# One diffusion-backbone step: expert results stored by GpSimd's indirect transfers, the last vectors loaded inside the expert loop, scores computed ahead of the turning

## Chip, cores and metric

The kernel runs on one core of a Trainium2 chip. The metric is the device time of one execution in microseconds (us), less is better; a time without other words is the median of the runs shown. The profile is one execution taken by the hardware profiler, its times counted from the first instruction.

## What is computed

One layer over 128 context tokens and 512 latent tokens of width 1024: a modulation by a condition, one input projection, three mixers side by side (neighbourhood attention, a bidirectional RG-LRU, a bidirectional Hyena), an output projection with a norm, and a mixture of experts with a second norm. The change touches the end of the mixers and, above all, the mixture of experts:

```python
def hier_moe(u, wg, bg, we, be, w_gate, w_up, w_down):
    g_idx = jnp.argmax(g_logits, axis=-1)                      # one of 4 groups
    top_p, top_i = lax.top_k(jax.nn.softmax(e_sel, axis=-1), TOP_K)   # two of its 4 experts
    ...
    h = jax.nn.silu(jnp.einsum('bld,edf->blef', u, w_gate)) * jnp.einsum('bld,edf->blef', u, w_up)
    return jnp.einsum('blef,ble,efd->bld', h, combine, w_down)
```

Each of the 640 tokens goes to two of 16 experts, which makes 1280 rows of 1024 floats (4 KB each). Around it stands `x = layer_norm(ALPHA * x + gate * f(...))`, with ALPHA = 2^0.25.

## The kernel before

The kernel is one hand-written program with a stream for each engine: SP issues most loads, ACT (ScalarE) and POOL (GpSimd) issue some, and semaphores order everything. Nothing is scheduled by a compiler; an instruction runs when those ahead of it on its engine have been issued and its waits are met.

**Projection** (PE lines L1547 and L1548). Twenty-two blocks of output columns; the weights come in eleven pieces of 1 MB (`w_in_piece`, L562) into two buffers. Behind each piece SP issues `clears` (L538): 512 KB of zeros into one tile of `y_scr`, the scratch in HBM that later takes the experts' results. Ten tiles of the 26 are cleared: those behind the 16 expert tiles.

**Hyena, second modulation, attention.** PE turns the sequence forward (`forward`, L1598) and back (`inverse`, L1646) twice (order o = 0, 1). Between these products it works through 16 blocks of the second modulation, `mod2(b)` (L1383), each of which needs a 1 MB block of weights from SP (L570, three buffers). DVE adds the results up in `mod2_rows(q)` (L2312). After the last inverse product DVE writes `HYT`, PE turns it into `MT` layout (L1675), ACT copies both channel halves out of PSUM (L1129 to L1131), and the attention loop over p = 4 to 19 starts: `scores` on PE (L1688, L1691), bias and maximum on DVE (L2382), exponential on ACT (L1169), `ptrans` on PE (L1701). Two products that nobody reads, `attn_dense` (L1732), stand between these.

**Experts.** A tile n = 0 to 15 is one expert with up to 128 rows. POOL gathers its token rows from `u_scr` by an indirect transfer over a list of token numbers (`token_rows`, L867); a lane without a token has a number beyond the bound and is skipped. PE transposes the rows (L1861), makes gate and up (L1874), turns the hidden rows (L1915) and makes down (L1928). ACT and DVE copy the two halves of the result to `yy` (L1288 and L2658), and ACT then waits for DVE's copy and issues the store of all 128 rows to `y_scr` (`rows_store`, L1294), ahead of its own next copy of hidden rows (L1281). `yy` has two buffers; a tile may write one only when the store of two tiles earlier has landed (`y_st`). SP loads gate and up weights, 2 MB an expert; ACT issues most of the down weights, 1 MB an expert.

**Overflow.** Tokens beyond 128 of one expert go to steps of three units of 32 lanes. The number of steps is read from memory on each engine (on POOL at L876) and a loop runs over them. In each step POOL copies a column of the token lists (L880), gathers the token rows of the step after it (L867), and PE, after the step's gate and up (L1887), transposes these rows (L1861) before it goes on to the step's down product (L1903). The last step's rows are used from SBUF, not from `y_scr`.

**End.** POOL waits until the stores have landed (L886 and L887) and gathers, for each of five groups of 128 tokens, the two rows of every token from `y_scr` (L900, ten transfers). SP loads four vectors, spread over 128 partitions, which the last norm needs (`second_norm`, L660 and L662, 512 KB each): it issues them after the overflow loop. PE adds up the rows by diagonal weights (L1985 for the rows of the last overflow step, L1993 for the gathered rows), DVE and ACT make the norm (L2732 to L2760, L1369 to L1373), and the result goes out.

Of the kernel before, what the change touches and what calls it, by code (L numbers as in the profile page):

```python
# [9 lines left out]
P = 128  # L10
D = 1024
KT = D // P
NCTX, NLAT = 128, 512
# [55 lines left out]
def build(nc, t):  # L69
# [8 lines left out]
    with ctx:  # L78
# [58 lines left out]
        tokens = ctx.enter_context(nc.sbuf_tensor("tokens", [P, LISTS], I32))  # L137
        tokens_ov = ctx.enter_context(nc.sbuf_tensor("tokens_ov", [P, 1], I32))
# [336 lines left out]
        k_st = sem("k_st")  # L475
# [59 lines left out]
        def _(eng):  # L535
# [64 lines left out]
            eng.wait_ge(yz_st, 16 * (NTILES - NE + TT - 1))  # L600
# [52 lines left out]
            eng.wait_ge(k_st, 48)  # L653
# [3 lines left out]
            def second_norm():  # L657

                for dst, name in ((l2g, "ln2_g"), (l2b, "ln2_b")):
                    eng.dma_start(dst, t[name].partition_broadcast(P)).then_inc(ld_g1, 16)  # L660
                for c in range(2):
                    eng.dma_start(g2b[:, c, :], mod_scr[c, 3 * D:4 * D].partition_broadcast(P)).then_inc(ld_g1, 16)  # L662
# [11 lines left out]
            eng.wait_ge(slots_rdy, 2)  # L674
# [30 lines left out]
            second_norm()  # L705
            eng.wait_ge(y_st[0], eng.snap(ns * 16 + 16 * (NE // 2)))
# [10 lines left out]
        def _(eng):  # L717
# [151 lines left out]

            for n in range(NE + 1):  # L870
# [4 lines left out]
            eng.wait_ge(slots_rdy, 2)  # L875
# [10 lines left out]
            eng.wait_ge(y_st[0], eng.snap(ns * 16 + 16 * (NE // 2 - 1)))  # L886
# [3 lines left out]
            eng.wait_ge(yz_st, 16 * (NTILES - NE + TT - 1))  # L890
            eng.wait_ge(slots_rdy, 3)
# [16 lines left out]
        def _(eng):  # L908
# [188 lines left out]
            eng.dma_start(t["new_k"], NK).then_inc(k_st, 16)  # L1097
            eng.wait_ge(v_ev, TT)
            eng.dma_start(t["new_v"], VT[:, 0, :]).then_inc(k_st, 16)
            eng.wait_ge(rg_fin, 1)  # L1100
            eng.dma_start(t["new_state"], hstate).then_inc(k_st, 16)
# [25 lines left out]
            for c in range(2):  # L1127
                eng.wait_ge(hyo_mm, c + 1)
                step(S.activation(MT[:, 6 + c, NCTX:NCTX + 256], B[4 + c][:, 0:256], ACT.Copy))  # L1129
                step(S.activation(MT[:, 6 + c, NCTX + 256:NTOK][:, ::-1], B[4 + c][:, 256:512], ACT.Copy))  # L1130
                S.activation(MT[:, 6 + c, 0:NCTX], B[6 + c][:, 0:NCTX], ACT.Copy).then_inc(hyo_ev, 2)  # L1131
                after(hyo_ev, 2)
# [1768 lines left out]
```

## Time and profile before

| what | value |
|---|---|
| median of 3 runs | 644.03 us (641.41 to 644.16) |
| the profiled execution's own time | 643.71 us |
| its span from first to last instruction | 641.8 us |
| PE busy | 607.4 us, 95% of the span |
| PE's share of the chain that ended last | 80% |
| DMA's share of that chain | 8% |
| moved by DMA | 157.84 MB, 246 GB/s on average |

The profile has a page and a trace that can be asked by line, by stretch of time and by wait. "Busy" is the time in which an engine's instructions ran; the chain that ended last is followed back from the last instruction, at each step to what released it, and is therefore the list of what the time depends on. For a DMA the profile gives the time from its issue to its landing.

### The profile page before, as it was taken

The page shows a single profiled execution, that of the slowest core. Times are in us where ns is not written, and L with a number is a line of the kernel's source. Part 1 is how long each engine was busy: PE and PEld are TensorE (multiplying, and loading weights), DVE is VectorE, ACT ScalarE, POOL GpSimd, SP SyncE. Part 2 cuts the span into 40 slices and gives each one's busy share as a digit, 9 for nine tenths or more (in the row PEclk, how much of TensorE's full clock was granted, in tenths as well). Part 3 has the DMA queues.
Part 4 walks back from the last instruction along what each step waited for, and adds up shares of the span by engine and source line. Part 5 has one row for each costly group of instructions (what it writes and reads, how often), then busy time and mean ns, then how long its engine had stood idle before and what let it go on. Part 6 is the DMA issues. An engine that isn't in the chain of part 4 may idle for free.

```text
span 641.8 us, 9281 instructions
## 1 busy us (share of the span) xinstructions
PE 607.4 (95%) x3346; PEld 455.4 (71%) x3346; DVE 438.7 (68%) x746; ACT 306.4 (48%) x506; POOL 177.2 (28%) x143
## 2 busy tenths in 40 slices
PE   6899999999999989999999999989999999999974
PEld 2237899999999966567888888656676767765332
DVE  3967776834993664456662698979989788671196
ACT  2659122334435533006895333916656566552334
POOL 1002333345561307050694071321101011000331
PEclk9999999999999999999999999999999999999988
DMA  8982843433431279853980824968999999999987
GB/s 293 363 285 111 285 125 103 132 132 125 138 100 65 91 271 345 304 197 89 315 272 6 293 71 165 320 232 324 370 394 405 393 368 411 410 371 404 342 285 131
DMA packets 39424, 157.84 MB, mean 246 GB/s; under 512 B 5999, under 2 KB 15599, under 8 KB 26834
## 3 DMA queue, kind: packets, MB, share of 16 engines
q1 hardware_dynamic: 25944, 109.64, 47.9%
q10 hardware_dynamic: 8026, 31.99, 13.0%
q0 software_dynamic: 5408, 15.61, 8.3%
q8 instruction: 27, 0.44, 0.3%
q14 instruction: 19, 0.16, 0.1%
HBM read 140.79 MB, written 22.97 MB: 255 GB/s over the span
## 4 chain that ended last, share of the span: by engine, by line
PE 80%; DMA 8%; DVE 5%; ACT 3%; issue 2%; POOL 1%; ACTq 0%; DVEq 0%; POOLq 0%
PE bank L1874 14%; PE bank L1547 12%; PE bank L1548 12%; PE bank L1928 9%; PE bank L1746 9%; PE bank L1718 3%; PE bank L1383 2%; PE bank L1993 2%; PE bank L1646 2%; PE bank L1861 2%; DMA arena<-in_w_mod 2%; PE bank L1450 2%; PE bank L1598 2%; PE bank L1701 2%; DMA u_scr<-arena 1%
## 5 line engine op out<-in xcount | busy, mean ns | idle before, releaser
L744 POOL TENSOR_TENSOR w_low<-arena,w_high 128x1024 fp32r<-128x1024 f32 x22 | 54.2, 2464 | 147.4 <-ACT w_high L938 147.4
L2512 DVE TENSOR_TENSOR gate_up_low<-arena,gate_up_high 128x1024 fp32r<-128x1024 f32 x64 | 75.3, 1221 | 20.7 <-ACT gate_up_high L1218 17.8
L938 ACT ACTIVATE w_high<-arena 128x1024 fp32r<-128x1024 f32 x22 | 23.2, 1058 | 86.9 <-PE bank L1548 85.2
L1218 ACT ACTIVATE gate_up_high<-arena 128x1024 fp32r<-128x1024 f32 x64 | 63.8, 1054 | 0.0
L1928 PE MATMUL bank<-arena 128*128 128x512 f32 x128 | 57.7, 593 | 0.6 <-ACT arena L1281 0.6
L1547 PE MATMUL bank<-u_high,w_high 128*128 128x320 f32 x176 | 56.3, 320 | 1.4 <-DVE u_low L2134 1.2
L867 POOL DMA_INDIRECT arena<-u_scr,tokens x17 | 17.2, 1011 | 137.2 <-PE bank L1861 128.3
L1548 PE MATMUL bank<-u_high,w_low 128*128 128x320 f32 x176 | 54.4, 309 | 0.0
L1547 PE MATMUL bank<-u_low,w_high 128*128 128x320 f32 x176 | 54.4, 309 | 0.0
L1548 PE MATMUL bank<-u_low,w_high 128*128 128x320 f32 x176 | 54.4, 309 | 0.0
L1548 PE MATMUL bank<-u_high,w_high 128*128 128x320 f32 x176 | 54.4, 309 | 0.0
L1547 PE MATMUL bank<-u_high,w_low 128*128 128x320 f32 x176 | 54.4, 309 | 0.0
L1874 PE MATMUL bank<-gate_up_high,xt_high 128*128 128x512 f32 x128 | 51.3, 401 | 1.4 <-DVE xt_low L2644 1.4
L1874 PE MATMUL bank<-gate_up_high,xt_low 128*128 128x512 f32 x128 | 50.0, 390 | 0.0
L1874 PE MATMUL bank<-gate_up_low,xt_high 128*128 128x512 f32 x128 | 50.0, 390 | 0.0
L1928 PEld LDWEIGHTS bank<-arena 128*128 128x128 f32 x128 | 23.2, 190 | 23.8 <-issue 23.0
L1547 PEld LDWEIGHTS bank<-u_high,w_high 128*128 128x128 f32 x176 | 33.1, 188 | 2.8 <-DVE u_low L2134 2.6
L1548 PEld LDWEIGHTS bank<-u_high,w_high 128*128 128x128 f32 x176 | 33.1, 188 | 0.2 <-issue 0.2
L1548 PEld LDWEIGHTS bank<-u_low,w_high 128*128 128x128 f32 x176 | 33.0, 188 | 0.0
L1548 PEld LDWEIGHTS bank<-u_high,w_low 128*128 128x128 f32 x176 | 33.0, 188 | 0.0
L1547 PEld LDWEIGHTS bank<-u_low,w_high 128*128 128x128 f32 x176 | 33.0, 188 | 0.0
L1547 PEld LDWEIGHTS bank<-u_high,w_low 128*128 128x128 f32 x176 | 33.0, 188 | 0.0
(433 smaller groups left out, 1370.8 us busy)
## 6 DMA issues: line engine op xcount, KB each, us to landing
arena<-in_moe_w_gu SPq DMA_DIRECT2D x38, 1024.0 KB, 9.1
arena<-in_w_mod SPq DMA_DIRECT2D x24, 1024.0 KB, 7.1
arena<-in_moe_w_down ACTq DMA_DIRECT2D x13, 1024.0 KB, 10.5
arena<-in_w_in SPq DMA_DIRECT2D x11, 1024.0 KB, 5.9
y_scr<-arena ACTq DMA_DIRECT2D x16, 512.0 KB, 6.9
arena<-in_moe_w_down SPq DMA_DIRECT2D x6, 1024.0 KB, 6.8
arena<-in_x SPq DMA_DIRECT2D x10, 512.0 KB, 8.1
y_scr<-arena SPq DMA_DIRECT2D x10, 512.0 KB, 6.9
```

The costliest lines, as they stand in the source:

```text
L744: G.tensor_tensor(WL[s_][:, :, w], ring[s_][:, :, w], WH[m % 2].bitcast(F), ALU.subtract).then_inc(wl_rdy, 1)
L867: eng.indirect_dma_start(xg[j], None, u_scr, bass.IndirectOffsetOnAxis(ap=which, axis=0), bounds_check=NTOK - 1, oob_is_err=False).then_in ...
L938: S.activation(WH[m % 2], ring[(m // 2) % 2][:, :, (m % 2) * P:(m % 2 + 1) * P], ACT.Copy).then_inc(wh_rdy, 1)
L1218: S.activation(WGH[j][c], raw_gu[s][:, c, :, :], ACT.Copy).then_inc(wgh_rdy, 1)
L1383: last = mm(bank[32 * g:32 * g + 32, :], cond32[k], w[:, 512 * g:512 * (g + 1)], start=(k == 0), stop=(k == KT - 1))
L1547: mm(B[1 + m % 2][:, 0:HALF], w, u[k][:, HALF:NTOK], start=first, stop=end)
L1548: last = mm(B[3 + m % 2][:, 0:HALF], w, u[k][:, 0:HALF], start=first, stop=end)
L1718: last = mm(B[6][:, hd], PTs[p % 2][:, j, a * P:(a + 1) * P], v, start=(a == 0), stop=(a == len(vs) - 1))
L1746: last = mm(B[2 * (i % 2) + b][:, :], x[j][:, k, :], w[p][c][:, k % 2, :], start=(k == 0 and q == 0), stop=(k == KT - 1 and q == 2))
L1874: last = mm(B[j][:, :], x[j][:, k, :], w[k // 2][:, k % 2, :], start=(k == 0 and q == 0), stop=(k == KT - 1 and q == 2))
L1928: last = mm(B[4 + b][:, :], hT[j][:, k, :], raw_dn[s][:, k, b * 512:(b + 1) * 512], start=(k == 0), stop=(k == 1))
L2512: tt_(WGL[s][c], raw_gu[s][:, c, :, :], WGH[j][c].bitcast(F), ALU.subtract).then_inc(wgl_rdy, 1)
```

## The change

1. Stores of the 16 expert tiles move from ACT's queue to POOL: `rows_scattered(n)` is an indirect transfer that writes row p of `yy` to the row of `y_scr` in column n of a new list `stores`, and skips a lane whose number is beyond the end of `y_scr`. DVE makes this list in `store_rows`, five small operations in tile 0. POOL issues the store of tile n - 4 behind the gather for tile n, and the stores of tiles 13 to 15 behind the last gather, ahead of the overflow loop. ACT no longer waits for DVE's copy in a static tile.
2. Since skipped rows of `y_scr` are no longer written, all 26 tiles are cleared, three behind each weight piece of the projection.
3. Overflow steps still store through ACT (`unit_store`), on a semaphore `scalar_st` of their own that `new_k`, `new_v` and `new_state` share.
4. The four vectors of the last norm are issued by SP behind the weights of experts 5, 7, 9 and 11.
5. `scores(4)` runs ahead of the turning of `HYT`; the second channel half is copied by DVE, the first by ACT behind its first exponentials. `attn_dense` goes. `mod2` blocks 12 to 15 each move one place earlier, and `mod2_rows(1)` runs inside the last inverse instead of behind it.

```diff
             def clears(n):
...
-                clear(y_scr, NE + n)
+                for k in range(3 * n, min(3 * n + 3, NTILES)):
+                    clear(y_scr, k)
...
+                if e in (5, 7, 9, 11):
+                    second_norm((e - 5) // 2)
-            eng.wait_ge(slots_rdy, 2)
+            eng.wait_ge(slots_rdy, 3)
...
-            second_norm()
-            eng.wait_ge(y_st[0], eng.snap(ns * 16 + 16 * (NE // 2)))
+            eng.wait_ge(scalar_st, eng.snap(ns * 16 + 48))
...
+            def rows_scattered(n):
+
+                eng.wait_ge(y_evA, n + 1)
+                eng.wait_ge(y_evB, n + 1)
+                eng.indirect_dma_start(y_scr, bass.IndirectOffsetOnAxis(ap=stores[:, n:n + 1], axis=0), yy[n % 2], None,
+                                       bounds_check=NTILES * P - 1, oob_is_err=False).then_inc(y_st[n % 2], 16)
+
             for n in range(NE + 1):
                 since(eng, xt_mm, n - 1)
                 token_rows(n % 2, tokens[:, n:n + 1])
                 if n == 1:
                     eng.sem_inc(xrows, 1)
-            eng.wait_ge(slots_rdy, 2)
+                elif n == 4:
+                    eng.wait_ge(yz_st, 16 * (NTILES + TT - 1))
+                    eng.wait_ge(slots_rdy, 2)
+                if n >= 4:
+                    rows_scattered(n - 4)
+            for n in range(NE - 3, NE):
+                rows_scattered(n)
+            eng.wait_ge(slots_rdy, 3)
             ns = eng.value_load(nsteps[0:1, 0:1], min_val=1, max_val=OV_STEPS)
...
             eng.wait_ge(y_st[1], 16 * (NE // 2))
-            eng.wait_ge(y_st[0], eng.snap(ns * 16 + 16 * (NE // 2 - 1)))
+            eng.wait_ge(y_st[0], 16 * (NE // 2))
+            eng.wait_ge(scalar_st, eng.snap(ns * 16 + 32))
...
-            def rows_store(n, j, row, rows=P):
+            def unit_store(n, row):
 
                 since(eng, y_evA, n + 1)
                 since(eng, y_evB, n + 1)
-                eng.dma_start(y_scr[bass.ds(row, rows), :], yy[j][0:rows, :]).then_inc(y_st[j], 16)
-
-            def expert_rows(n, j, row):
-
-                rows_out(n, j)
-                rows_store(n, j, row)
+                eng.dma_start(y_scr[bass.ds(row, LANES), :], yy[0][0:LANES, :]).then_inc(scalar_st, 16)
...
-                    expert_rows(n - 1, 1 - j, row)
+                    rows_out(n - 1, 1 - j)
...
-                    if o and ft == 0:
-                        mod2(10)
-                    if ft in (1, 3):
-                        mod2((11 if o else 2) + ft // 2)
+                    if o:
+                        for b in ((10,), (11, 12), (), (13,), (14,))[ft]:
+                            mod2(b)
+                    elif ft in (1, 3):
+                        mod2(2 + ft // 2)
...
-                    elif i < 2:
-                        mod2(14 + i)
+                    elif i == 0:
+                        mod2(15)
...
             forward(1)
-            mod2(13)
             inverse(1)
+            eng.wait_ge(z_next, 6)
+            scores(4)
             eng.wait_ge(z_next, 8)
...
-            scores(4)
-            eng.wait_ge(hyo_ev, 2)
-            attn_dense(1)
             for p in range(4, 19):
...
                 scores(p + 1)
                 if p == 4:
-                    attn_dense(1)
                     eng.wait_ge(hyo_ev, 4)
...
+                    if o and i == 0:
+                        mod2_rows(1)
...
-            mod2_rows(1)
-
+
+            def second_channels():
+
+                eng.wait_ge(hyo_mm, 2)
+                V.tensor_copy(MT[:, 7, NCTX:NCTX + 256], B[5][:, 0:256])
+                V.tensor_copy(MT[:, 7, NCTX + 256:NTOK][:, ::-1], B[5][:, 256:512])
+                V.tensor_copy(MT[:, 7, 0:NCTX], B[7][:, 0:NCTX]).then_inc(hyo_ev, 2)
...
+            def store_rows():
+
+                step(stt(tidf, token_id[:, 0, 0:1], float(UNIT), token_id[:, 0, 1:2], ALU.mult, ALU.add))
+                step(ts_(TI, cn, 1.0, tidf, ALU.max, ALU.subtract))
+                step(ts_(TI, TI, 1024.5, 8192.0, ALU.is_le, ALU.mult))
+                step(stt(TI, TI, tidf, pcols("ebase", NE), ALU.add, ALU.add))
+                ts_(stores[:, :], TI, 1024.0, None, ALU.add).then_inc(slots_rdy, 1)
+                after(slots_rdy)
...
                 if n == 0:
+                    store_rows()
                     overflow_counts()
```

## Rows read from the trace of the kernel before

**Rows 1.** Stretches: length, PE, PEld, DVE, ACT, POOL busy, PE clock, DMA share, GB/s

```profile
66.00:228.00 162.00, 161.68 (x1084) 157.19 (x1086) 108.76 (x139) 62.39 (x87) 62.99 (x26) 1.00 0.40 128
442.00:587.00 145.00, 145.00 (x616) 102.91 (x616) 113.97 (x180) 84.90 (x126) 12.95 (x13) 1.00 0.99 389
587.00:602.00 15.00, 13.45 (x77) 5.15 (x78) 2.90 (x6) 5.39 (x14) 1.21 (x2) 1.00 1.00 383
613.00:616.60 3.60, 3.39 (x5) 1.60 (x6) 3.50 (x6) 0.00 (x0) 1.47 (x2) 0.58 1.03 420
```

**Rows 2.** Chain that ended last, 574 to 642 us: start, length, what

```profile
587.15 0.34 ACTq L1294
...
587.60 0.39 ACT arena L1281
...
588.04 3.71 PE bank L1928 x8
...
592.55 8.74 DMA y_scr<-arena
...
606.16 6.72 DMA arena<-y_scr,slots
...
613.21 5.10 PE bank L1993 x8
```

**Rows 3.** Timeline, 574 to 614 us: start, length, engine, line, operation [idle before]

```profile
587.66 0.18 POOL L880 COPY tokens_ov<-tokens 128x1 int32 x1 [22.27 <-PE bank L1861]
...
589.04 1.02 POOL L867 DMA_INDIRECT arena<-u_scr,tokens_ov  x1 [1.19 <-issue]
...
591.67 7.07 PE L1887 MATMUL bank<-arena 128*32 128x512 f32 x48
...
591.78 0.69 DVE L2658 COPY arena<-bank 128x512 f32<-128x512 f32 x1 [3.58 <-PE bank L1928]
...
598.67 1.16 PE L1861 MATMUL bank<-arena 128*128 128x128 f32 x8
...
606.01 3.67 PE L1985 MATMUL bank<-arena 128*128 128x512 f32 x8
```

**Rows 4.** Line L867 in the whole run: the indirect gathers of token rows

```profile
DMA to landing us min/median/max: 4.3/8.9/10.7
```

**Rows 5.** Line L867 from 589 to 590 us: the gather in the overflow loop

```profile
DMA to landing us min/median/max: 7.6/7.6/7.6
```

**Rows 6.** Line L839: POOL's plain stores of 512 KB, 380 to 394 us

```profile
DMA to landing us min/median/max: 2.9/3.3/7.1
```

**Rows 7.** Line L876: POOL's read of the number of overflow steps

```profile
L876 POOLq TENSOR_LOAD <-overflow_steps x1: 507/507/507, 564.2 to 564.2; - x1
```

**Rows 8.** DMA queues of the page: packets, MB, share of 16 engines

```profile
q0 software_dynamic: 5408, 15.61, 8.3%
```

**Rows 9.** Line L562 whole: landing of the eleven weight pieces

```profile
DMA to landing us min/median/max: 4.6/5.9/9.0
```

**Rows 10.** Line L562 at 197.5 us: the last piece, no clear behind it

```profile
DMA to landing us min/median/max: 4.6/4.6/4.6
```

**Rows 11.** Waits of ACT from 48 to 230 us: total, times, longest

```profile
ACT w_high L938 <- DMA arena<-in_w_in: 1.7, 2, 1.4
```

**Rows 12.** Timeline, 264 to 304 us: Hyena's last inverse, start of the attention loop

```profile
278.89 3.72 PE L1646 MATMUL bank<-arena 128*128 128x256 f32 x16 [0.21 <-POOL arena L787]
...
282.54 1.06 PE L1383 MATMUL bank<-arena 128*32 128x512 f32 x8
...
289.94 2.84 DVE L2312 SCALAR_TENSOR_TENSOR arena<-bank,arena 2x512 f32<-2x512 f32 x4
...
294.93 0.82 PE L1701 MATMUL bank<-arena 128*128 128x128 f32 x6
```

**Rows 13.** Line L570 at 272.0 us: the load of modulation block 14

```profile
DMA to landing us min/median/max: 7.7/7.7/7.7
```

**Rows 14.** Timeline, 424 to 470 us, DVE: a small operation of tile 0

```profile
438.28 0.17 DVE L2577 TENSOR_SCALAR arena<-bank 128x16 f32<-128x16 f32 x1
```

More of the change, by code:

```diff
@@ L137, in build @@
         tokens = ctx.enter_context(nc.sbuf_tensor("tokens", [P, LISTS], I32))
+        stores = ctx.enter_context(nc.sbuf_tensor("store_rows", [P, NE], I32))
         tokens_ov = ctx.enter_context(nc.sbuf_tensor("tokens_ov", [P, 1], I32))
@@ L1126, in _, with first_channels @@
             inverse_half(1)
[L1127 to L1132, printed above, removed]
+            def first_channels():
+                eng.wait_ge(hyo_mm, 1)
+                S.activation(MT[:, 6, NCTX:NCTX + 256], B[4][:, 0:256], ACT.Copy)
+                S.activation(MT[:, 6, NCTX + 256:NTOK][:, ::-1], B[4][:, 256:512], ACT.Copy)
+                S.activation(MT[:, 6, 0:NCTX], B[6][:, 0:NCTX], ACT.Copy).then_inc(hyo_ev, 2)
             def ot_copy(blk):
@@ L1656, in inverse @@
                             mod2(b)
-                    elif i < 2:
-                        mod2(14 + i)
-            eng.wait_ge(nk_ev, 1)
-            forward(0)
-            mod2(4)
-            ctx_turned()
-            mod2(5)
-            inverse(0)
-            eng.wait_ge(o_rdy, 1)
-            mm(B[2][:, :], ident, consts[:, 2 * KT:2 * KT + 512], start=True, stop=True)
-            forward(1)
-            mod2(13)
-            inverse(1)
-            eng.wait_ge(z_next, 8)
-            for c in range(2):
-                for i in range(TT):
-                    dst = B[6 + c][:, 0:P] if i == 0 else B[4 + c][:, (i - 1) * P:i * P]
-                    last = T.transpose(dst, HYT[:, i, c * P:(c + 1) * P], ident)
-                last.then_inc(hyo_mm, 1)
+                    elif i == 0:
+                        mod2(15)
             def scores(p):
@@ L1693, in scores @@
                 last.then_inc(s_mm, 1)
+            eng.wait_ge(nk_ev, 1)
+            forward(0)
+            mod2(4)
+            ctx_turned()
+            mod2(5)
+            inverse(0)
+            eng.wait_ge(o_rdy, 1)
+            mm(B[2][:, :], ident, consts[:, 2 * KT:2 * KT + 512], start=True, stop=True)
+            forward(1)
+            inverse(1)
+            eng.wait_ge(z_next, 6)
+            scores(4)
+            eng.wait_ge(z_next, 8)
+            for c in range(2):
+                for i in range(TT):
+                    dst = B[6 + c][:, 0:P] if i == 0 else B[4 + c][:, (i - 1) * P:i * P]
+                    last = T.transpose(dst, HYT[:, i, c * P:(c + 1) * P], ident)
+                last.then_inc(hyo_mm, 1)
             def ptrans(p):
@@ L1727, in otrans @@
                 last.then_inc(ot_mm, 1)
-            def attn_dense(n):
-                for b in range(n):
-                    mm(B[6][:, :], ident, consts[:, 2 * KT:2 * KT + 512], start=True, stop=True)
             def mix(i, b, kh):
```

55 lines of the change are left out of this document (33 added, 22 removed).

## Prediction

> **What bounds the kernel now.** I read the stretches first. In the projection PE is busy 161.68 of 162 us while the DMA engines are busy 40% of it; in the expert loop PE is busy all of 145 us, and the DMA engines 99% [rows 1]. So in both PE sets the pace, and in the loop DMA is close behind it: fewer bytes there give PE nothing, more bytes could cost. Behind the loop this turns round. From 587 to 602 us PE is busy 13.45 of 15 us, and on the chain that ended last there stands not PE but one store: the rows of expert 15, issued at 592.55, landed 8.74 us later at 601.29 [rows 2]. Only then may POOL gather the results. Its fourth gather is issued at 606.16, that is 4.87 us after the landing, and takes 6.72 us [rows 2]. PE ended its own work (L1985) at 606.01 + 3.67 = 609.68 [rows 3] and goes on at 613.21, after 3.53 us of nothing. The next eight products take 5.10 us [rows 2], where eight of the same shape just before took 3.67 [rows 3]: PE was idle 3.5 us, and then the granted clock was 0.58 on average from 613 to 616.6 [rows 1], most of it at the lower of its two levels, 1.2 GHz instead of 2.4. From there the chain is PE to the end. So the reader is to see that a sooner landing of one store is worth up to 3.5 us, and 1.4 us (5.10 - 3.67) more if PE does not stop.
>
> **The expert loop: costed at nothing.** Do skipped lanes save bytes? POOL's queue moved 15.61 MB [rows 8]. Ten gathers of results, five stores to `u_scr` and four to the output are 19 x 0.524 MB, the masks 0.39 MB, together 10.35 MB. The 18 gathers of tokens thus moved 5.26 MB, or 1284 rows of 4 KB, where full lists would be 9.4 MB. They carry the 1280 token rows and nothing else, so the new stores will move at most 5.24 MB instead of 8.39 MB. At least 3.1 MB less, against 2.1 MB of vectors that come in: the loop's traffic falls a little, PE's pace stays. What could break the cover is a slow store: a tile may overwrite `yy` only when the store of two tiles before has landed. A tile takes 10 us (616 products at 42 a tile in 145 us), so about 20 us are there; the indirect gathers in this loop land in 8.9 us, at most 10.7 [rows 4], after an issue of 1.02 [rows 3]. It fits. On POOL a store waits for ACT's and DVE's copies, and the gather of the next tile is queued behind it; that gather has its rows two tiles early, so nobody waits. `store_rows` is five operations like the one of 0.17 us [rows 14], with their gaps 1 us, once; DVE is free 31 of 145 us in the loop [rows 1], some 2 us a tile. I take 0, and 1 us as the other end if tile 0 has no slack. Taking the store off ACT lets the copy of hidden rows go sooner; within the loop the gate product covers it.
>
> **Behind the loop: where the gain is.** Step by step, against the rows of before.
> 1. ACT's store issue (587.15) stands on the chain ahead of its copy (587.60), for which PE waits until 588.04 [rows 2]. Without it: 0.45 us sooner. So the down product of expert 15 and DVE's copy, which ends at 591.78 + 0.69 [rows 3], come to 592.0, and PE reaches the transposes of the next step's rows at 598.67 - 0.45 = 598.2.
> 2. POOL now issues the store of expert 15 at 592.0, and this is a new wait: behind it on POOL stand the read of the step count and the gather for the overflow loop, which before was issued at 589.04, with nothing ahead of it [rows 3]. Issue 1.02, read 0.51 [rows 7], about 0.4 for the registers around it (an estimate from the gaps), copy 0.18, gap 1.19, as in rows 3: the gather is issued at 595.3, 6.3 us later than before. PE needs it at 598.2.
> 3. How soon does it land? The list is empty (PE ran one step: 48 products in L1887 [rows 3] are 8 x 3 in two passes), but before it took 7.6 us all the same [rows 5], behind full queues. POOL's plain stores took 2.9 us at best [rows 6]. So 598.2 to 602.9. I take 3.5 us, near the lower end: what SP and POOL issue from 587 on is two down weights (2.1 MB) and two stores of at most 0.52 MB, at 383 GB/s [rows 1] 8 us, so done by about 595; the 2.1 MB of vectors that followed the store of before are gone. It lands at 598.8; PE stands 0.6 us.
> 4. PE then ends L1985 at 609.68 - 0.45 + 0.6 = 609.8.
> 5. The store of expert 15 lands between 2.9 us [rows 6] and 8.74 us [rows 2] after 592.0. With one down weight ahead of it, 2.7 us at 383 GB/s, I take 5.5: 597.5. The fourth gather follows by 4.87 and takes 6.72: 609.1, with before's 0.33 until PE moves 609.4. That is before 609.8, so PE no longer waits for it.
> 6. PE goes on at 609.8 instead of 613.21, 3.4 us sooner, and without its stop 1.4 us faster: **4.8 us**. DVE's part of the norm starts as much sooner with its rows; I price it 0.
>
> For step 3 there is a rule of the Trainium skill that the rows do not bear out: "DMA: Bandwidth & Descriptors", section Queues, rings and completion order, says that each DMA engine serves the queues that have work in turn, packet by packet. An empty list on POOL's queue would then hardly wait for megabytes on SP's. It waited 7.6 us [rows 5], so I go by the rows; what the rule would give is rival D.
>
> **The attention start: 0.** Three things shift. Block 12 of the second modulation, a product of 1.06 us [rows 12], now stands ahead of the last forward products, which puts the inverse from 278.89 to 279.9. Block 14 now stands ahead of the inverse too; its buffer comes free no sooner than before, at 272.0, and its load lands 7.7 us later [rows 13], at 279.7. Its product ends at 280.8, so the inverse starts 1.9 us late; half of that returns, since block 15 no longer stands behind it. Against this, the 2.84 us of `mod2_rows` no longer stand between the last inverse and the first maximum [rows 12], and the scores are there already. DVE starts the maximum at once, at 291.8 instead of 292.8; but ACT's three copies now stand behind its exponentials and ahead of the first `ptrans` (294.93 [rows 12]). By this sum it comes to 295.1 with the late load, and 0.8 sooner if the load is in time. Range -0.8 to +1, value 0; `attn_dense` stood in waits and gives 0.
>
> **The clears: +0.3 us.** Sixteen more of 0.52 MB, 8.4 MB in a stretch that moves 128 GB/s at 40% [rows 1]; that fits. But a weight piece with no clear behind it landed in 4.6 us [rows 10], the middle one in 5.9 [rows 9], so a clear behind a piece may cost the piece 1.3 us; two more, 0 to 2.6. ACT waited for pieces twice, 1.7 us in all [rows 11], and PE did not follow. If the slack is gone at the first piece and at a late one, it costs 3 us; I take 0.3.
>
> **Sum.** -4.8 + 0 + 0.3 = -4.5. The profiled execution took 643.71 us (span 641.8), 0.3 below the median: **639.2 us**.
>
> **Rivals.**
> - B, the gather stays slow. It lands after 7.6 us as before: PE stands 4.7 us, L1985 ends at 613.9, 0.7 later than PE went on before, the clock falls as before, and nothing is won: 643.7 + 0.7 + 0.3 = 644.7; with half of that, 642. For it: the 99%, and the empty list's 7.6 us. Against it: the 2.1 MB that went. That the stores do not skip their lanes comes to the same: the queues stay as full as before. The 5.26 MB speak against it.
> - C, the clears hold up the pieces: 639.2 - 0.3 + 3 = 641.9.
> - D, the queues do not hold each other up: gather and store land in 2.9 us, POOL is free for the result gathers at 596.3, PE never stops and goes on at 609.2: 4.0 + 1.4, and the block in time 0.8: 643.7 - 6.2 = 637.5.
> - E, slower. The gather of the overflow loop lies behind the last store in POOL's own queue and takes the longest gather's 10.7 us [rows 4]: it lands at 606.0, PE stands 7.8 us, L1985 ends at 617.0, 3.8 later than 613.21: 643.7 + 3.8 + 0.3 = 647.8. It decides against the change from 6.9 us of landing on, where PE's stop of 4.0 us eats step 6's lead.
>
> **How the numbers follow.** Forecast 0.50, B 0.19, C 0.12, D 0.13, E 0.06. The range 636.8 to 644.6 takes in the forecast with the attention's range, C, D and most of B, and leaves out E and the ends. About 0.5% (3.2 us) is what a measurement can tell from no change: faster is below 640.8, which D and nine tenths of the forecast are: 0.58. Within it B, C and the rest: 0.36. Slower is E: 0.06.
>
> **What would show it.** In the changed profile: tiles of 10 us with PE at 145 of 145; the gather of the overflow loop issued near 595 and landed before 599; the store of expert 15 landed by 598; L1993 following L1985 with no gap and no fall of the clock; the first `ptrans` within 1 us of 294.9; no wait of PE in the projection. I am wrong if PE waits at the transposes behind L1887 for several us, if a tile is longer than 10 us, or if the gain stands ahead of 580 us.

## The result, and the profile after

The changed kernel takes 643.2 us (median of 20 executions, 640.29 to 647.57), the kernel before in the same session 645.51 (20 executions): a ratio of 0.9958, 95% interval 0.9939 to 0.9977. That is 2.7 us by the ratio, 1.5 to 3.9 by its interval, where 4.5 were forecast. The direction was right; the size was not.

The same stretches as in [rows 1], of the changed kernel (columns as there: busy time of PE, PEld, DVE, ACT and POOL, then the granted clock, the DMA share and GB/s):

```profile
66.00:228.00 162.00, 161.69 (x1085) 157.28 (x1087) 108.72 (x140) 62.31 (x87) 62.94 (x26) 1.00 0.52 167
442.00:587.00 145.00, 145.00 (x614) 102.96 (x613) 115.09 (x181) 84.36 (x126) 30.80 (x28) 1.00 0.99 385
587.00:602.00 15.00, 11.90 (x64) 4.79 (x63) 1.83 (x4) 3.42 (x11) 4.06 (x6) 0.93 0.64 241
613.00:616.60 3.60, 3.60 (x10) 1.65 (x9) 3.50 (x6) 0.00 (x0) 0.43 (x1) 1.00 1.01 407
```

The clears cost the projection nothing (161.69 of 162 as before, at 52% of the DMA time instead of 40%). From 613 to 616.6 us the clock no longer falls. But from 587 to 602 PE is busy 11.90 us where it was 13.45: the stop has moved ahead. The chain of waits that answers to [rows 2] says where the stop went (start, us, what; "x8" counts instructions; line numbers are some 2 to 12 higher than before, L1861 is L1873, L1985 is L1997, L1993 is L2005):

```profile
593.60 6.40 DMA arena<-u_scr,tokens_ov
600.00 0.04 issue
600.04 1.99 PE bank L1873 x8
...
602.98 5.48 PE bank L1915 x24
608.46 1.05 PE bank L1985 x2
609.52 3.67 PE bank L1997 x8
613.20 3.43 PE bank L2005 x8
```

The store of expert 15 no longer stands on the chain. In its place stands the overflow gather, with an empty list: issued at 593.60, landed 6.40 us later. PE had ended the unit's gate product at 596.95 and stood 3.1 us, as its timeline shows [idle before and what ended it]:

```profile
600.04 1.97 PE L1873 MATMUL bank<-arena 128*128 128x128 f32 x8 [3.10 <-DMA arena<-u_scr,tokens_ov]
```

Then the transposes took 1.99 us where they had taken 1.16 [rows 3], and the unit's down product (`unit_down`, L1915) 5.48 us, where the same 24 products take 3.63 at full clock. So PE came to L2005 at 613.20, against 613.21 before [rows 2], and only the 1.7 us from there (3.43 instead of 5.10) were left. Counted from the end of the expert loop it came later than before, since the loop itself ended 1.1 us sooner (581.85 against 582.91).

How the gather's time went is seen in single microseconds of the changed kernel (columns as above):

```profile
594.00:595.00 1.00, 1.00 (x9) 0.25 (x6) 0.00 (x0) 0.00 (x0) 0.65 (x1) 1.00 0.99 418
595.00:596.00 1.00, 1.00 (x12) 0.33 (x9) 0.00 (x0) 0.00 (x0) 0.00 (x0) 1.00 0.79 308
596.00:597.00 1.00, 0.95 (x9) 0.04 (x3) 0.00 (x0) 0.00 (x0) 0.00 (x0) 1.00 0.54 221
597.00:598.00 1.00, 0.00 (x0) 0.00 (x0) 0.42 (x2) 0.38 (x1) 0.00 (x0) 1.00 0.40 156
598.00:599.00 1.00, 0.00 (x0) 0.00 (x0) 0.42 (x1) 0.00 (x0) 0.00 (x0) 1.00 0.20 78
599.00:600.00 1.00, 0.00 (x0) 0.00 (x0) 0.00 (x0) 0.00 (x0) 0.00 (x0) 0.96 0.04 12
600.00:601.00 1.00, 0.96 (x5) 0.96 (x6) 0.00 (x0) 0.00 (x0) 0.29 (x1) 0.50 0.00 0
```

The DMA engines do not run dry together. Their busy share falls from 0.99 to 0.04 over 5 us. Spread evenly, the work left at 595 (0.79 + 0.54 + 0.40 + 0.20 + 0.04 us) would have ended at 597.0; the last of it ended at 600, and the gather landed with the last. In the last row PE starts again, at 0.50 of the clock, that is 1.2 GHz. Two other transfers landed at the same moment: the third unit's down weights (line L689, issued 590.12) at 599.8 and the store of expert 15 (L876, issued 591.53) at 599.6, by these rows of the two lines:

```profile
L689 SPq DMA_DIRECT2D arena<-in_moe_w_down x1: 333/333/333, 590.1 to 590.1; - x1
...
DMA to landing us min/median/max: 9.7/9.7/9.7
```

```profile
L876 POOL DMA_INDIRECT y_scr<-arena,store_rows x1: 970/970/970, 591.5 to 591.5; - x1
...
DMA to landing us min/median/max: 8.1/8.1/8.1
```

The trace has sixteen raises of a semaphore for each transfer, and the landing is the last: those of the load come from 595.49 to 599.82, eight of them by 596.1; those of the store from 595.66 to 599.65; those of the gather from 596.05 to 600.00.

The end has moved as well. Line L78 holds each engine's last instructions; first the kernel before, then the changed one:

```profile
L78 POOLq DRAIN  x1: 7168/7168/7168, 634.4 to 634.4; - x1
...
L78 SPq DRAIN  x1: 13/13/13, 641.6 to 641.6; - x1
```

```profile
L78 POOLq DRAIN  x1: 7797/7797/7797, 633.1 to 633.1; - x1
...
L78 SPq DRAIN  x1: 13/13/13, 640.2 to 640.2; - x1
```

Before, POOL's drain and SP's ended together, at 641.6. Now POOL's ends at 640.9, 0.7 us behind SP's: the core waits for POOL. In the kernel's second profile (after_again) it ends 0.4 us behind.

### The profile page after: what moved, and what is told of

Its sections match the earlier page's. It is cut to its first block, busy times and chain, and to the rows that moved or that the text cites. A ratio compares the mean times of both kernels' runs of the same rounds, so it can differ in the third digit from the quotient of the medians.

```text
span 641.1 us, 9310 instructions
## 1 busy us (share of the span) xinstructions
PE 606.9 (95%) x3342; PEld 455.6 (71%) x3342; DVE 441.7 (69%) x754; ACT 304.5 (47%) x503; POOL 197.2 (31%) x159
## 3 DMA queue, kind: packets, MB, share of 16 engines
q0 software_dynamic: 7712, 20.65, 10.4%
## 4 chain that ended last, share of the span: by engine, by line
PE 82%; DVE 7%; DMA 6%; ACT 2%; issue 2%; ACTq 0%; DVEq 0%; POOLq 0%; POOL 0%
PE bank L1886 14%; PE bank L1566 12%; PE bank L1567 12%; PE bank L1940 9%; PE bank L1762 9%; DMA arena<-in_w_mod 3%; PE bank L1402 3%; PE bank L1873 3%; PE bank L1739 3%; PE bank L1666 2%; PE bank L1469 2%; PE bank L2005 2%; PE bank L1722 2%; PE bank L1997 1%; PE bank L1617 1%
## 5 line engine op out<-in xcount | busy, mean ns | idle before, releaser
L876 POOL DMA_INDIRECT y_scr<-arena,store_rows x16 | 18.6, 1165 | 83.0 <-DVE arena L2692 78.5
L869 POOL DMA_INDIRECT arena<-u_scr,tokens x17 | 18.2, 1072 | 62.1 <-PE bank L1873 53.3
L1566 PEld LDWEIGHTS bank<-u_high,w_low 128*128 128x128 f32 x176 | 33.0, 188 | 0.0
## 6 DMA issues: line engine op xcount, KB each, us to landing
arena<-in_moe_w_gu SPq DMA_DIRECT2D x38, 1024.0 KB, 11.9
```

The lines of the kernel that those rows point to most:

```text
L1566: mm(B[1 + m % 2][:, 0:HALF], w, u[k][:, HALF:NTOK], start=first, stop=end)
```

## The experiments

All are told by one table, so that parts of one execution can be compared: the expert loop from the start of its first gate product to the end of its last; from there to the start of the sum's second part (L1993 before, L2005 after) and to the end of the last product; from that to the end of the span; and from the projection's last product to the attention's first transposes (L1701, L1722). All in us, from the starts and ends of these lines' instructions in each profile. The times are medians of the timed executions; before_again, after_again, no_third_down, no_store_15 and blocks_back are one execution.

| kernel | time | ratio (95%) | loop | to the sum | to last product | to the end | attention start |
|---|---|---|---|---|---|---|---|
| before | 645.5 | | 155.66 | 30.30 | 50.84 | 8.09 | 67.18 |
| before_again | 644.5 | | 155.65 | 30.78 | 51.34 | 8.08 | 67.04 |
| changed | 643.2 | 0.9958 (0.9939-0.9977) | 155.85 | 31.18 | 50.23 | 9.06 | 66.66 |
| after_again | 643.3 | | 157.17 | 29.91 | 48.95 | 8.54 | 65.97 |
| gather_first | 645.5 | 0.9989 (0.9962-1.0016) | 155.65 | 31.53 | 53.43 | 8.58 | 66.58 |
| dense_fill | 643.2 | 0.9959 (0.9932-0.9987) | 155.70 | 30.49 | 49.54 | 9.08 | 66.56 |
| vectors_back | 643.4 | 0.9969 (0.9945-0.9993) | 155.63 | 30.91 | 49.96 | 9.00 | 65.64 |
| vectors_alone | 645.3 | 0.9984 (0.9952-1.0016) | 157.20 | 29.68 | 48.72 | 8.33 | 67.24 |
| turn_last | 642.9 | 0.9953 (0.9928-0.9978) | 155.67 | 29.50 | 48.65 | 8.80 | 68.92 |
| turned_and_held | 643.4 | 0.9966 (0.9944-0.9989) | 156.90 | 32.24 | 53.08 | 8.51 | 67.16 |
| no_third_down | 640.1 | | 156.42 | 26.44 | 45.59 | 9.34 | 66.27 |
| no_store_15 | 639.8 | | 155.83 | 26.78 | 45.83 | 8.89 | 66.51 |
| third_early | 643.5 | 0.9965 (0.9941-0.9990) | 157.88 | 29.74 | 48.88 | 8.46 | 66.00 |
| three_mended | 643.9 | 0.9973 (0.9944-1.0001) | 158.13 | 28.34 | 47.49 | 9.62 | 68.83 |
| blocks_back | 644.4 | | 156.74 | 30.57 | 49.62 | 8.75 | 68.63 |
| vectors_last | 640.6 | 0.9932 (0.9913-0.9950) | 155.67 | 28.16 | 47.31 | 9.06 | 67.28 |
| vectors_first | 641.7 | 0.9944 (0.9926-0.9963) | 157.26 | 26.96 | 46.11 | 9.47 | 66.61 |

The parts come from one profiled execution, and that can lie far from the median: it took 647.5 us in turned_and_held (median 643.4) and 647.0 in three_mended (643.9), but 642.5 in vectors_alone (645.3), 640.8 in vectors_back (643.4) and 639.2 in vectors_last (640.6). The loop and the part behind it are to be read together. The changed kernel's second profile has a loop 1.3 us longer and a tail to the last product 1.3 us shorter than its first, and vectors_alone against before is alike. The two together are 206.5 and 207.0 us before, 206.1 in both profiles of the changed kernel.

**Is the gather late because of what stands ahead of it on POOL?** gather_first issues it ahead of the store of 15:

```diff
-            for n in range(NE - 3, NE):
+            for n in range(NE - 3, NE - 1):
                 rows_scattered(n)
...
                 token_rows(1, tokens_ov[:, :])
+            rows_scattered(NE - 1)
```

> The changed kernel with one move: on POOL the store of expert 15 stands behind the gather of the overflow step instead of ahead of it. Theory Q (the gather landed late because the store of 15 and the last loads of the unit lay ahead of it in the DMA engines): it is issued near 589.5 instead of 593.60, lands after 4 to 6 us, before PE needs it at 596.95; the transposes run at full clock (1.0 us instead of 1.99), unit_down takes 3.6 us instead of 5.48, L1997 ends near 607. Then the fourth gather of results, which landed near 610.6 in the changed kernel, is late: PE stands some 3.5 us ahead of L2005 and the clock falls there, so that only 0.5 to 1 us is won in all. Rival R (a gather with an empty list takes 6 to 7.5 us wherever it stands): it lands near 596.5, the rest is the same; the landing tells the two apart. Rival S (the store of 15 is put off by the move and so all the result gathers): no gain, or 1 us slower.

Its own landing (line L869 at 589.2 us), and the chain behind it:

```profile
L869 POOL DMA_INDIRECT arena<-u_scr,tokens_ov x1: 1052/1052/1052, 589.2 to 589.2; - x1
...
DMA to landing us min/median/max: 10.2/10.2/10.2
```

```profile
591.78 8.87 DMA y_scr<-arena,store_rows
...
605.49 8.07 DMA arena<-y_scr,slots
...
613.61 6.45 PE bank L2006 x8
```

Issued 4.4 us sooner it landed at 599.4, not at 593 to 595.5: theory Q falls as it was stated, and R was too kind (10.2 us, not 7.5). PE, less late, then met the next bound. The fourth gather of results took 8.07 us instead of 6.1, PE stood, and the sum's first eight products took 6.45 us: slower than the changed kernel by 2.0 us (the ratios differ by 0.0031, but their intervals overlap).

**What does the clock take?** dense_fill puts six products of no use (`mm(B[7], ident, ...)`) between the unit's gate product and the transposes.

> The changed kernel with six products of no use between the unit's gate product and the transposes that wait for the overflow gather: some 2.6 us of work in a stop of 3.1 us. If what the late gather cost was mostly the clock, the transposes take 1.0 us instead of 1.99 and unit_down 3.6 instead of 5.48; L1997 ends 2.8 us sooner, and PE goes on at L2005 near 610.9, when the fourth gather of results has landed: 2.3 us faster in the trace, about 641 by the median of 643.2. If the clock falls for another reason (or the products run over the landing), nothing is won or 0.5 us is lost.

```profile
590.21 7.00 PE bank L1899 x48
597.21 5.35 PE bank L1980 x12
602.56 0.90 PE bank L1873 x8
...
604.41 3.63 PE bank L1915 x24
...
612.77 3.43 PE bank L2008 x8
```

They took 5.35 us, twice my figure (each is two records of 0.45), so they ran 2.6 us over the landing. Even so loop and tail to the last product are together 0.8 us shorter (205.2 against 206.1): the transposes took 0.90 and unit_down 3.63. The half clock behind the stop had cost (1.99 - 0.90) + (5.48 - 3.63) = 2.9 us in the changed kernel's first profile, nearly as much as the stop (3.1); in its second profile it cost 1.4 (1.31 and 4.62). The median is the changed kernel's, 643.2: the 2.3 us that were expected did not come.

**Did moving the vectors help the tail?** vectors_back undoes part four (four `second_norm(q)` behind the unit's loads); vectors_alone does it alone on the kernel before.

> The changed kernel with the four last vectors (2.1 MB) loaded where the kernel before had them, behind the unit's loads. Theory Q: they are issued from 590.5 on, ahead of the store of 15 and of the overflow gather; at 385 GB/s that is 5.4 us more in the queues, so the gather lands near 605 instead of 600.0, PE stands 5 us longer, and the time is 4 to 6 us above that of the changed kernel: slower than the kernel before by 2 to 3. Rival (queues hardly hold each other up, or the vectors' place is of no account): within 1 us of the changed kernel.

```profile
591.72 7.66 DMA arena<-u_scr,tokens_ov
...
599.43 1.47 PE bank L1873 x8
...
601.85 4.45 PE bank L1915 x24
```

2.1 MB more in the queues made the gather 1.3 us later (7.66 against 6.40), not 5.4, and the time is the same. The rival was right: the vectors' place hardly shows in the time.

> The kernel before with part four alone: the four last vectors behind experts 5, 7, 9 and 11, the stores whole and on ACT as they were. If the loop has no room for 2.1 MB more (its DMA engines were busy 99%), PE waits in it and it is up to 4 us longer than 145. If it has, the loop stays, the store of 15 lands as before after about 8.7 us (the vectors were issued behind it), the fourth gather of results lands in 4.5 to 5.5 us instead of 6.72, and PE goes on near 611.5 instead of 613.21: 1.5 to 2 us faster, and 1.4 more if the clock does not fall.

```profile
521.34 14.01 DMA arena<-in_moe_w_gu
...
592.61 10.65 DMA arena<-in_moe_w_down
```

The loop has no full room for them: 157.20 us instead of 155.66, with a load of gate and up weights on the chain that landed after 14.01 us. The tail won 2.1 us to the last product although PE now waited for the third unit's down weights (10.65 us); in all no change that can be told.

**Is it the useless wait, or what lies behind it?** The gather's rows are those of a next step that this input does not have. turn_last moves their transposes, and ACT's and DVE's copies, behind unit_down:

```diff
                 unit_gate_up(i, n)
-                rows_transposed(n + 1, 1, 1)
                 hidden_transposed(n, 0)
                 unit_down(i, n)
+                rows_transposed(n + 1, 1, 1)
```

> The changed kernel with one thing moved: in the overflow step PE transposes the next step's rows behind unit_down instead of ahead of it, and ACT's and DVE's copies of them go behind the copies of the unit's results. So PE no longer waits for the overflow gather at 597, whose list is empty. If the gather alone made the stop: unit_down starts near 18.5 us behind the last gate product instead of 21.1, PE's next bound is the fourth gather of results (landed 610.6 in the changed kernel, 28.7 us behind the last gate product), and the first product of the results' sum comes 2 us sooner; but PE then stands up to 3 us there and the clock may fall at that place, which gives back 1.7 to 3: 0 to 2 us faster than the changed kernel. If the third unit's down weights (issued 590.12, landed 599.8) are as late as the gather, unit_down starts no sooner than 599.5 and the gain is 1.5 us at most.

```profile
592.39 10.59 DMA arena<-in_moe_w_down
...
603.11 5.02 PE bank L1915 x24
```

The gather is off the chain and the third unit's load is on it, landed after 10.59 us: the second case of the expectation. Loop and tail together are 1.8 us shorter (204.3 against 206.1), but the attention started late in this profile, and the medians (642.9 and 643.2) cannot be told apart. turned_and_held keeps PE busy as well (two products of no use at each of two places) and puts block 14 behind the first inverse half.

> As the kernel with the transposes behind unit_down, and PE kept busy: two products of no use (0.89 us each by the kernel with six of them) ahead of the hidden transposes, two more ahead of the sum of results; and block 14 of the second modulation back behind the first half of the inverse. If the clock is what a stop costs behind its own length, no product of the tail runs at half clock, the first product of the results' sum comes when the fourth gather has landed, 28.7 to 29 us behind the last gate product instead of 31.2: 2.3 us faster than the changed kernel there. If block 14's load held the inverse, the inverse ends 59.5 us behind the projection instead of 61.0, and the first transposes of the attention come 0.5 to 1 us sooner. Together near 640.5 against 643.2. If the gathers of results are what is late in any case, the tail gains nothing.

Its unit_down started 17.73 us behind the loop and ran at full clock, and yet the sum came at 32.24. Two lines of its timeline and two of its chain:

```profile
606.66 0.93 POOL L916 DMA_INDIRECT arena<-y_scr,slots  x1 [0.30 <-PE bank L1874]
606.79 0.38 ACTq L1318 DMA_DIRECT2D y_scr<-arena  x1
```

```profile
606.66 9.62 DMA arena<-y_scr,slots
...
616.32 5.40 PE bank L2009 x8
```

PE came sooner, and so ACT stored the unit's rows (0.4 MB) at 606.79, 0.13 us behind the issue of the fourth gather of results, which then took 9.62 us. Over all profiles the two go together: with the store 0.1 to 0.9 us behind it the fourth gather took 8.1 to 9.6 us (turned_and_held, gather_first, before_again), with the store 2 us or more behind it, or left out, 5.7 to 7.0. In the profile of before the store came 0.06 us ahead of it, and it took 6.72. No run moves this store alone, so that it is the cause is argued and not shown. This profile is also the slowest of the kernel's twelve executions. What block 14's place is worth it cannot tell: another block was late instead (inverse ended 61.6 behind the projection, 61.1 in the changed kernel).

**Which transfer holds the gather?** Two kernels each leave one out. no_third_down has no load of the third unit's down weights and no down product of that unit, no_store_15 no store of expert 15; those results are then missing from the output.

> The changed kernel without the load of the third unit's down weights (1 MB, issued at 590.12 in the changed kernel) and without that unit's down products; the results of that unit are left out. If the gather of the overflow step waits for loads that other queues have issued to the same DMA engines, it lands 2 to 3 us sooner than its 6.4. If it waits for what is ahead of it in POOL's own queue alone, it lands as before, after 6 to 6.5 us, and so does the store of expert 15 (8.1).

> The changed kernel without the store of expert 15's rows (its results are left out of the sum). If the overflow gather waits for the store ahead of it in POOL's queue, it lands within 3 us of its issue. If it waits for the loads (the third unit's down weights, which landed at 599.8, above all), it still lands after 5 us or more of being issued near 592, that is near 598. The gathers of results start some 3 us sooner, since no store of expert 15 is waited for; if they bound PE, the first product of the results' sum comes sooner by what is left of that.

Landings of the overflow gather, without the load and without the store (lines L867 and L869):

```profile
L867 POOL DMA_INDIRECT arena<-u_scr,tokens_ov x1: 1055/1055/1055, 595.1 to 595.1; - x1
...
DMA to landing us min/median/max: 3.6/3.6/3.6
```

```profile
L869 POOL DMA_INDIRECT arena<-u_scr,tokens_ov x1: 1057/1057/1057, 590.3 to 590.3; - x1
...
DMA to landing us min/median/max: 9.3/9.3/9.3
```

Without the 1 MB load it landed in 3.6 us, which is my step 3; the store of 15 took 5.5, which is my step 5. Without the store, it landed in 9.3, at 599.6, with the load (599.8). So the load on SP's queue set it, and the store ahead of it on POOL's queue did not. In the eight profiles in which this load is the last large one and was issued ahead of the gather or up to 1.2 us behind it, the gather landed from 0.5 us before to 0.4 us after it. Where it was issued 2.9 to 3.2 us behind the gather (before, before_again, vectors_alone), the gather landed 3.9 to 4.5 us ahead of it. In vectors_back, where the four vectors follow that load, the load landed at 596.6, the last vector at 602.1, and the gather in between, at 599.4. The sum came 4.7 and 4.4 us sooner than in the changed kernel's first profile.

**Can the load be had sooner?** third_early, on top of turn_last, gives these weights a place that is free with expert 15's last gate product and issues them ahead of the second unit's:

```diff
+                eng.wait_ge(gu_mm, NE)
+                unit_down(2, eng.snap(e[2] * FE))
                 eng.wait_ge(unit_free, eng.snap(i * 4 + 4))
                 unit_down(1, eng.snap(e[1] * FE))
-                eng.wait_ge(dn_mm, eng.snap(i + NE))
-                unit_down(2, eng.snap(e[2] * FE))
```

> As the kernel with the transposes behind unit_down, and the third unit's down weights go to a place that comes free with expert 15's last gate product, so that SP can issue their load some 8 us sooner, ahead of the second unit's. Theory: that 1 MB, issued last, is what the slowest DMA engines are still busy with when the store of expert 15 and the overflow gather land; issued 8 us sooner the store of 15 lands after 6 to 7 us instead of 8.1 to 8.6, unit_down starts 17.7 us behind the last gate product instead of 19.0 and meets no wait, the fourth gather of results lands 1 to 2 us sooner, and the first product of the results' sum comes near 28 instead of 29.5: 1 to 1.5 us faster than with the transposes moved alone. Rival: the bytes are the same and only change their order, so the second unit's load is late in place of the third's and nothing is won. A further rival from the kernel with the transposes moved and PE held: PE comes sooner, and with it the unit's store of 0.4 MB, which then meets the gathers of results; the fourth lands 2 to 3 us later and the gain is eaten.

Mostly the rival: the second unit's load is now the late one (14.4 us), the store of 15 landed after 8.24, the fourth gather after 6.95, and the sum came at 29.74 (29.50 in turn_last). three_mended adds to it no store of the unit's rows, two products of no use, and before's order of the modulation's blocks; blocks_back has that order alone.

> All that the runs so far point to, on the changed kernel: transposes of the next step's rows behind unit_down; the third unit's down weights loaded early; the unit's rows no longer stored to memory (the last step's are taken from the buffer, so as it stands this kernel serves the one overflow step that this input has); two products of no use ahead of the hidden transposes against a fall of the clock; and the blocks of the second modulation in the order of the kernel before, the rest of the attention's start as changed. The unit's store no longer meets the gathers of results: the fourth lands in 6 us, the first product of the results' sum comes 26.5 to 28 us behind the last gate product instead of 31.2 and the last 46 to 47 instead of 50.2. The inverse ends 59.5 us behind the projection instead of 61, the attention's first transposes come 65 to 66 instead of 66.6. Together 4 to 5 us under the changed kernel's 643.2, near 638.5. If the gathers are as slow without the store, 1.5 us of that is lost.

> The changed kernel with the blocks of the second modulation in the order of the kernel before, the rest of the attention's start as changed. If PE waited ahead of the inverse for a block loaded late, the inverse ends 59.5 us behind the projection as before (61.0 to 63.3 in the changed kernel and its kin, 60.1 once) and the attention's first transposes come 1 to 1.5 us sooner than 66.6. If the order is of no account, both stay. The modulation's rows are then added one half later on DVE; if that stands in the way, the transposes come no sooner.

In three_mended the tail did nearly what was expected (28.34 to the sum, 47.49 to the last product), but the loop lasted 158.13 and the attention started at 68.83, in an execution 3.1 us above the median. blocks_back shows why the latter, in its chain:

```profile
278.66 3.72 PE bank L1665 x16
...
289.99 0.65 DVE arena L2324
...
297.59 0.85 PE bank L1722 x6
```

The first inverse half starts at 278.66, 51.75 us behind the projection. In the changed kernel, where PE waits for block 14 until 279.5, it starts at 280.63, 52.79 behind it. So the late block costs 1.0 us against this order. But DVE's rows of the modulation (L2324) then stand behind the last half, and the attention comes 2.0 us later (68.63 against 66.66). The changed order pays mostly: the attention starts 65.6 to 67.3 us behind the projection in ten of its eleven profiles, and as late as here (68.92) only in turn_last, where an earlier block was late.

**The loop, and the fastest version.** vectors_last and vectors_first have three_mended's tail and the changed order of blocks; they differ in the vectors' place alone.

> The changed kernel with the mended tail (transposes behind unit_down, third unit's down weights early, no store of the unit's rows, so that it serves one overflow step, and two products of no use ahead of the hidden transposes), the modulation's blocks as changed, and the four vectors behind the loop as in the kernel before. If the vectors in the loop are what made it up to 2.5 us longer, it lasts 155.6 to 155.7 us (first gate product to the last's end) as in the three profiles without them; the tail takes 48 to 49 us to the last product, 1.3 us above that with the vectors in the loop; together near 641. If the loop's length varies for another reason, it lies between 155.7 and 158 here too, and the time is 643.

> The same with the four vectors behind the loads of expert 2, in the loop's first tiles, and none behind the loop. If the loop's DMA time is full from the first tile on, it is 1 to 2.5 us longer than 155.6; if there is room where the first experts' weights are in place, it stays at 155.7, and the tail takes 47 to 47.5 us to the last product: near 640. If only the place in the middle is bad, this is the fastest of all.

> The changed kernel once more, for a second profile. If the vectors make its loop uneven, it lasts 155.7 to 158 us (155.9 in the first profile); the overflow gather lands 5.9 to 6.5 us after its issue again and PE stops at the transposes for 2.5 to 3.5 us; the attention's first transposes come 66 to 69 us behind the projection (66.7).

The chain of after_again, in the loop:

```profile
521.81 16.19 DMA arena<-in_moe_w_gu
...
538.08 1.07 ACT gate_up_high L1238
```

With the vectors behind the loop it lasts 155.67 us, with them in its first tiles 157.26. Over all profiles: 155.63 to 155.67 in four without them, 155.65 to 158.13 in thirteen with them, on average 156.65. Where it lasts 156.4 us or more, a gate and up load that took 13 to 16 us is on the chain, issued behind one of the vectors. vectors_last, chain of its tail:

```profile
590.57 7.62 DMA y_scr<-arena,store_rows
...
602.90 6.12 DMA arena<-y_scr,slots
...
609.07 3.70 PE bank L2006 x8
```

No product of the tail runs at half clock; the fourth gather takes 6.12 us. At 640.6 us (ratio 0.9932, interval 0.9913 to 0.9950) it is the fastest complete kernel here, though as it stands it serves one overflow step. Its interval and the changed kernel's overlap by 0.0011, so that it is faster than the changed kernel is likely and not shown.

## Why the prediction was wrong, point by point

The step that failed is step 3, the landing of the overflow gather: 3.5 us were taken and 6.4 measured. PE stood 3.1 us for it instead of 0.6, and the half clock behind this stop, which step 4 put at nothing, took another 2.9 us (1.4 in after_again). From the first gate product to the last product the change won 0.4 to 0.9 us, where steps 1 to 6 and the loop's 0 promised 4.8. The sign that the prediction had named for being wrong, PE waiting several us at the transposes, is the one that came.

- **What bounds the kernel.** Right: PE in projection and loop, one landing behind the loop, and the clock behind PE's stop.
- **Loop at 0.** The bytes were right: POOL's queue moved 20.65 MB, 5.04 more than [rows 8], that is 1230 rows of 4 KB. No store was waited for. The price was right in the changed kernel's first profile (155.85) and missed in the second (157.17); the mean of thirteen is 1.0 us over the loops without the vectors. The step weighed bytes alone; in the chains of the long loops a single load of the next weights, queued on SP behind a vector, is late while the sum of bytes fits.
- **Step 1**, 0.45 us: 0.73 (the unit's gate product ends 15.10 us behind the loop instead of 15.83). **Step 2**, gather issued 6.3 us later at 595.3: 593.60; counted from the loop's end 11.8 us where 12.4 were forecast. Right.
- **Step 3 failed.** The gather was to land after 3.5 us, since SP's and POOL's transfers would be "done by about 595"; it took 6.40 (6.7 in after_again). Bytes over GB/s give at best when the engines are done on average (597.0 by the shares above, and 593.60 + 3.5 is 597.1). The last of them was done at 600, with the load issued at 590.12. no_third_down, without this load, gave the 3.6 us. What the Trainium skill says fits this: "DMA: Bandwidth & Descriptors", section Why a DMA increments its semaphore by 16 and not by 1, has up to 16 engines finish a transfer independently, and it has landed when all have; the falling share and the raises spread over 4 us agree. The same page of the Trainium skill, section Queues, rings and completion order, lets an engine's completion mark land only behind its earlier writes, across its queues; the three landings within 0.4 us agree. Why the gather of gather_first, issued ahead of the two others, landed no sooner than 599.4 stays open.
- **Step 4**, L1985 (now L1997) ends at 609.8: at 613.19. PE stood 3.1 us instead of 0.6, and the half clock took 2.9, which the prediction had only at the place where the clock fell before.
- **Step 5**, store of 15 in 5.5 us: 8.1, from the same cause (5.5 in no_third_down), so the fourth gather landed at 610.6 and not at 609.1. Hidden by step 4's miss; with the gather in time it would have been the next bound.
- **Step 6**, 3.4 + 1.4 us. The first part came to nothing: the sum starts 30.30 and 30.78 us behind the loop before, 31.18 and 29.91 after. The second came: from there to the last product 20.5 us before, 19.05 after.
- **DVE at the end, 0.** Right for DVE, but the end is POOL's drain: 0.5 to 1.0 us lost behind the last product (8.1 against 8.5 and 9.1).
- **Attention start, 0** (-0.8 to +1): 0.5 and 1.1 us won. Block 14 landed late as said (279.5, forecast 279.7), and the inverse started at 280.63 (forecast 280.8).
- **Clears, +0.3:** 0.
- **The rivals.** B, the gather stays slow, was nearest: its "half of that, 642" meant a landing between 3.5 and 7.6 us, and 6.4 it was; but the clock fell at another place than B had it. D fell with the 6.4 us, and so did its opposite, strictly first come, first served, with vectors_back's 1.3 us for 2.1 MB. C and E fell.

By the two pairs of profiles the parts are: up to the projection's end +0.2, attention -0.8, from there to the loop -0.5 (one of the two profiles, 131.5 us against 132.3 to 132.4), loop +0.9, up to the sum 0, from there to the last product -1.5, end +0.7. That is -1.0 us, where the timed medians say -2.3. The rest is within what single executions scatter; it was not settled.

## What to carry to other kernels

Price a transfer's landing behind full queues by the last DMA engine, not by bytes over GB/s: look for the latest large load of weights issued ahead of it or just behind it, and take that load's landing from a row. Here that held within 0.5 us in eight profiles; with the four vectors behind the load (vectors_back) the gather landed 2.8 us after the load. When one wait is taken off a chain, name the next two in line and what an earlier engine will trigger; here each of three mended waits showed another, and with PE earlier a useless store came among the gathers that PE waited for. A wait for data that no later step reads is best moved off the path, not made shorter.

## What was not expected of the hardware

- An indirect gather whose list is empty took 3.6 us (no_third_down) to 10.2 us (gather_first). Issued 4.4 us sooner it landed 0.6 us sooner (gather_first).
- A load of one 4 KB row to all partitions landed in 13.9 to 19.2 us in the changed kernel's loop, where the gate and up loads, twice as large, have a median of 11.9 (all 38 of the run).
- POOL's last drain took 7.3 to 8.0 us in the fourteen profiles with the indirect stores, and was the last to end in the changed kernel; in the three without them it took 6.9 to 7.2. That the stores lengthen it was not tried.
